# Running the streams' tokens ahead of the two prompt halves in a fused encoder layer

### What does this kernel compute?

```python
def layer_forward(x, cache_k, cache_v, cache_conv, ...):
    xn = rms_norm(x, g_mix)
    q, k, v, c, gt = jnp.split(xn @ w_in, SPLITS, axis=-1)     # 7168 columns
    ...
    # prompt: block-causal differential attention; streams: over cache and new keys
    o = diff_attend(q, k, v, lam, mask)
    attn_out = o @ w_attn_out
    conv_out, conv_state = conv_branch(c, hist, w_dw, ...)     # GLU, depthwise conv of width 31, LayerNorm, swish, matmul
    h = x + (ga * attn_out + gc * conv_out) @ w_out
    y = h + peer(rms_norm(h, g_ffn), w_pq, sub_keys, expert_u, expert_v)
    return y, k, v, conv_state

def peer(...):                                                 # per token: 8 heads x 16 experts
    q = (xt @ w_pq)...; s = q . sub_keys; ts, ti = top_k(s, 16); best_s, best_j = top_k(sums, 16)
    u = expert_u[idx]; act = gelu(u . xt); w = softmax(best_s) * act
    return jnp.einsum('thk,thkd->td', w, expert_v[idx])
```

### What was edited?

The groups run in another order: streams (group 0), first prompt half (`EARLY`, 1), second prompt half (`LATE`, 2). The tiles of the expert part follow: tile 0 is the streams', 1 to 4 the prompt's. The tables by group are reordered, except `DVE_TAPS`, which stays by position: the streams now have 14 of the 31 taps on VectorE and 17 on TensorE, the first prompt half 7 and 24. The conv history of the streams is loaded at the start; it lies in `kT`, so the first prompt half waits for its store before it writes keys. The free slots come at another time: four (in `v` and `kT`) late in the second prompt half's front, in place of two in the middle of the kernel and two later.

```diff
-T_OF = (256, 256, STREAMS * NEW)
-NT = (2, 2, 1)
-FIRST_ROW = (0, 256, PROMPT)
-FIRST_TILE = (0, 2, 4)
+T_OF = (STREAMS * NEW, 256, 256)
+NT = (1, 2, 2)
+FIRST_ROW = (PROMPT, 0, 256)
+FIRST_TILE = (0, 1, 3)
 GROUPS = 3
-LIVE = 2
+LIVE, EARLY, LATE = 0, 1, 2
...
 DVE_TAPS = (14, 7, 7)
...
-COST_GLU = (7, 7, 5)
-COST_CONV = (5, 5, 4)
-COST_ATTEND = (5, 6, 6)
-COST_ONORM = (1.5, 1.5, 1)
+COST_GLU = (5, 7, 7)
+COST_CONV = (4, 5, 5)
+COST_ATTEND = (6, 5, 6)
+COST_ONORM = (1, 1.5, 1.5)
...
-    grown = [(item_of(marks["attended", 1] + 9), 2), (item_of(marks["attended", LIVE] + 12), 2), (item_of(marks["routed", LIVE] + 12), 3)]
+    grown = [(item_of(marks["attended", LATE] + 12), 4), (item_of(marks["routed", LATE] + 12), 3)]
...
         for at in range(W_RING):
             load(at)
+        sp.dma_start(us_r, hist).then_inc(hist_in, 16)
...
+                if g == EARLY:
+                    sp.wait_ge(k_stored, 16)
...
-            if b == 2 and g == LIVE:
-                sp.wait_ge(p_ps, 64)
-                sp.wait_ge(k_stored, 16)
-                sp.dma_start(us_r, hist).then_inc(hist_in, 16)
...
+            if i == 4 and g == EARLY:
+                act.wait_ge(conv_added, DT * (LIVE + 1))
+                act.wait_ge(c_stored, 16)
```

More of the change, by code:

```diff
@@ L33, with half_of, group_of @@
 NKEYS = 128
-T_OF = (256, 256, STREAMS * NEW)
-NT = (2, 2, 1)
-FIRST_ROW = (0, 256, PROMPT)
-FIRST_TILE = (0, 2, 4)
+T_OF = (STREAMS * NEW, 256, 256)
+NT = (1, 2, 2)
+FIRST_ROW = (PROMPT, 0, 256)
+FIRST_TILE = (0, 1, 3)
 GROUPS = 3
-LIVE = 2
+LIVE, EARLY, LATE = 0, 1, 2
+def half_of(g):
+    return g - EARLY
+def group_of(tile):
+    return max(g for g in range(GROUPS) if tile >= FIRST_TILE[g])
 DVE_TAPS = (14, 7, 7)
@@ L381, in encoder @@
     kT_s = xn_r[:, 1024:2048].rearrange("p (h t) -> p h t", h=HEADS)
-    m_of = [u_r[:, 0:2048].rearrange("p (c t) -> p c t", c=DT)] * 2 + [qo_r[:, 1024:2048].rearrange("p (c t) -> p c t", c=DT)]
+    m_of = [qo_r[:, 1024:2048].rearrange("p (c t) -> p c t", c=DT)] + [u_r[:, 0:2048].rearrange("p (c t) -> p c t", c=DT)] * 2
     bd_r = u_r[:, 0:2048]
@@ L519, in _ @@
     def _(pool):
-        nc.gpsimd.memset(u[:, :, 0:HIST], 0.0).then_inc(hist_zero, 1)
         def free(m):
@@ L533, in free @@
             elif SLOT[m] >= FIRST_SLOTS + 2:
-                pool.wait_ge(conv_added, GROUPS * DT)
-                pool.wait_ge(c_stored, 32)
+                pool.wait_ge(p_ps, 64)
+                pool.wait_ge(k_stored, 32)
             elif SLOT[m] >= FIRST_SLOTS:
                 pool.wait_ge(p_out, 32)
-                pool.wait_ge(v_stored, 32)
+                pool.wait_ge(v_stored, 48)
         for i in range(GATHERS):
@@ L700, in attend_prompt @@
         def attend_prompt(g, k):
-            base = 16 * g
+            base = 16 * half_of(g)
             def logits(n):
                 h, t = divmod(n, 2)
-                keys_n = (2 * g + t + 1) * P
+                keys_n = (2 * half_of(g) + t + 1) * P
                 if n == 0:
@@ L721, in turn @@
                     pe.wait_ge(p_pTs, base + n)
-                for c in range(2 * g + n % 2 + 1):
+                for c in range(2 * half_of(g) + n % 2 + 1):
                     last = nc.tensor.transpose(p_T[:, c * P:(c + 1) * P], probs[n % 2][:, 0, c * P:(c + 1) * P], ident)
@@ L727, in weighted @@
                 h, t = divmod(n, 2)
-                tiles = 2 * g + t + 1
+                tiles = 2 * half_of(g) + t + 1
                 pe.wait_ge(p_pTs, base + n + 1)
@@ L731, in weighted @@
                 if t == 0:
-                    pe.wait_ge(p_done, 8 * g + h)
+                    pe.wait_ge(p_done, 8 * half_of(g) + h)
                 for c in range(tiles):
@@ L759, in lnsum @@
             else:
-                pe.wait_ge(p_done, HEADS * (g + 1))
+                pe.wait_ge(p_done, HEADS * (half_of(g) + 1))
             aux_free(a)
@@ L865, in conv @@
                     pe.wait_ge(hist_in, 16)
-                elif g == 0:
+                elif g == EARLY:
                     pe.wait_ge(hist_zero, 1)
@@ L958, in qk_out @@
             else:
-                dst = kT[:, h:h + 2, g * T:(g + 1) * T]
+                dst = kT[:, h:h + 2, half_of(g) * T:(half_of(g) + 1) * T]
             nc.scalar.activation(dst, bank(n)[:, 0:2 * T].rearrange("p (h t) -> p h t", h=2), ACT.Copy, scale=col(C_GQ + i // 4)).then_inc(blk_act, 1)
@@ L968, in values_out @@
             n = block_number(g, V + i)
-            first = 2 * g
-            if i == 0 and g == LIVE:
-                act.wait_ge(hx_stored[3], 32)
+            first = 2 * half_of(g)
             act.wait_ge(blk_ps, n + 1)
@@ L980, in values_out @@
                 act.dma_start(k_s, xn_r[:, 1024:2048]).then_inc(k_stored, 16)
-            if i == 3 and g == 1:
+            if i == 3 and g == LATE:
                 act.wait_ge(head_ready, 8 * (g + 1))
@@ L1017, in attend_prompt @@
         def attend_prompt(g, k):
-            base = 16 * g
+            base = 16 * half_of(g)
             if k < 16:
-                n = (2 * g + k % 2 + 1) * P
+                n = (2 * half_of(g) + k % 2 + 1) * P
                 exp_and_log()
@@ L1029, in attend_prompt @@
                 c = k - 2
-                n = (2 * g + c % 2 + 1) * P
+                n = (2 * half_of(g) + c % 2 + 1) * P
                 act.wait_ge(p_pT, base + c + 1)
@@ L1063, in onorm @@
                 else:
-                    act.wait_ge(p_done, 8 * (g + 1))
+                    act.wait_ge(p_done, 8 * (half_of(g) + 1))
             if h < HEADS:
@@ L1141, in search @@
             if piece == 0:
-                stored = 8 * (tile // 2) + h
+                stored = 8 * group_of(tile) + h
                 act.wait_ge(sc_stored[stored % 2], 16 * (stored // 2 + 1))
@@ L1179, in gather @@
                 act.wait_ge(y_done, tile)
-                act.dma_start(y_s if tile == TILES else y_p[(tile - 1) * P:tile * P, :], uv[SLOT[h_item(tile - 1)]][:, 0:D]).then_inc(y_stored, 16)
+                act.dma_start(y_s if tile == 1 else y_p[(tile - 2) * P:(tile - 1) * P, :], uv[SLOT[h_item(tile - 1)]][:, 0:D]).then_inc(y_stored, 16)
         @front.part
@@ L1196, in conv @@
         def conv(g, j, part):
-            if j == DT - 1 and part == TAP_PARTS - 1 and g == 1:
+            if j == DT - 1 and part == TAP_PARTS - 1 and g == LATE:
                 act.wait_ge(blk_dve, emptied(block_number(g, GLU + 7)))
@@ L1231, in norm @@
             if g == LIVE:
-                dve.wait_ge(aux_ps, AUX * g)
                 nc.vector.memset(bd_r, 0.0).then_inc(bd_zero, 1)
@@ L1246, in glu_out @@
                 dve.wait_ge(hist_in, 16)
-            if j == 0 and g == 0:
-                dve.wait_ge(hist_zero, 1)
-            if j == 0 and g == 1:
+            if j == 0 and g == EARLY:
+                dve.wait_ge(aux_ps, AUX * g)
+                nc.vector.memset(u[:, :, 0:HIST], 0.0).then_inc(hist_zero, 1)
+            if j == 0 and g == LATE:
                 did(nc.vector.tensor_copy(u[:, :, 0:HIST], tails))
@@ L1291, in conv @@
                 settled()
+            if j == 0 and part == 0 and g == EARLY:
+                dve.wait_ge(hist_zero, 1)
+                dve.wait_ge(v_stored, 16)
             for k in range(DVE_TAPS[g] * part // TAP_PARTS, DVE_TAPS[g] * (part + 1) // TAP_PARTS):
@@ L1299, in conv @@
                     nc.vector.scalar_tensor_tensor(dst, src, w, dst, ALU.mult, ALU.add).then_inc(tap, 1)
-            if j == DT - 1 and part == TAP_PARTS - 1 and g == 0:
+            if j == DT - 1 and part == TAP_PARTS - 1 and g == EARLY:
                 nc.vector.tensor_copy(tails, u[:, :, 256:256 + HIST]).then_inc(tail_kept, 1)
@@ L1399, in merge_out @@
             T = T_OF[g]
-            if j == 0 and g == 0:
+            if j == 0 and g == EARLY:
                 dve.wait_ge(tail_kept, 1)
-            elif j == 0 and g == 1:
-                dve.wait_ge(c_stored, 16)
+            elif j == 0 and g == LATE:
+                dve.wait_ge(c_stored, 32)
             dve.wait_ge(blk_act, emptied(n - 1))
```

### What does the profiler show before the change?

The page is one execution under the profiler, slowest core; times in us unless marked ns, Lnnn a source line. Parts: engine busy times, 40 slices in busy tenths (PEclk is TensorE's granted clock), DMA queues, the critical chain, the costliest instruction groups (busy, mean ns, idle before and its releaser), DMA issues.

```text
span 2626.6 us, 30003 instructions
## 1 busy us (share of the span) xinstructions
PE 1794.8 (68%) x10772; PEld 1218.2 (46%) x10772; DVE 1459.4 (56%) x4012; ACT 716.9 (27%) x1607; POOL 730.1 (28%) x650
## 2 busy tenths in 40 slices
PE   8998898468995767798777676778656433233333
PEld 7877686346663544476555454556544100000000
DVE  1048101346556867666544357887345776577764
ACT  1245301022345654521112135654111100011000
POOL 0000000213332423342222233334222544344442
PEclk9999998789997988899888787877887655566655
DMA  4420245878998877999999999999999999999996
GB/s 168 144 96 1 95 145 190 342 302 349 420 421 340 330 260 284 373 411 421 417 372 364 383 420 411 386 393 406 377 407 422 420 421 420 366 421 421 421 421 280
DMA packets 134851, 882.75 MB, mean 336 GB/s; under 512 B 16688, under 2 KB 23216, under 8 KB 32304
## 3 DMA queue, kind: packets, MB, share of 16 engines
q0 software_dynamic: 92880, 673.75, 63.4%
q1 hardware_dynamic: 24448, 171.37, 17.0%
q10 hardware_dynamic: 17376, 35.72, 3.9%
HBM read 860.80 MB, written 19.98 MB: 335 GB/s over the span
## 4 chain that ended last, share of the span: by engine, by line
PE 42%; DMA 38%; DVE 8%; issue 5%; ACT 3%; POOL 2%; ACTq 0%; SPq 0%; DVEq 0%; POOLq 0%; another core or an unknown queue 0%
DMA uv<-in_exp_uv,idx 25%; PE psum L580 17%; PE psum L856 10%; PE psum L876 6%; PE psum L594 3%; DMA kT<-in_exp_uv,idx 3%; DMA v<-in_exp_uv,idx 2%; POOL uv L554 2%; DMA xs<-hx 2%; DVE uv L1521 2%; DMA scs<-work 1%; DMA srch<-scs 1%; DMA w<-in_wts 1%; ACT L899 1%; DMA w<-in_exp_uv,idx 1%
## 5 line engine op out<-in xcount | busy, mean ns | idle before, releaser
L554 POOL DMA_INDIRECT uv<-in_exp_uv,idx x490 | 559.7, 1142 | 1544.2 <-PE psum L856 926.7
L1521 DVE CUSTOM_DVE_ANT_0 uv<-uv,xs 128x1024 f32<-128x1024 f32 x490 | 594.2, 1223 | 419.6 <-DMA uv<-in_exp_uv,idx 381.8
L856 PE MATMUL psum<-uv,wst 128*32 128x512 f32 x1960 | 425.7, 857 | 404.1 <-DVE wst L1498 376.7
L580 PE MATMUL psum<-xn,w 128*128 128x256 f32 (+1 forms) x3072 | 596.2, 354 | 19.7 <-DMA w<-in_wts 15.9
L580 PEld LDWEIGHTS psum<-xn,w 128*128 128x128 f32 x3072 | 518.7, 197 | 119.4 <-issue 46.5
L856 PEld LDWEIGHTS psum<-uv,wst 128*32 128x32 f32 x1960 | 74.9, 137 | 583.7 <-DVE wst L1498 426.0
L1173 ACT ACTIVATE small<-small 128x4 f32<-128x4 f32 x160 | 32.8, 205 | 801.8 <-DVE small L1521 795.2
L856 PE MATMUL psum<-v,wst 128*32 128x512 f32 x296 | 145.0, 898 | 59.9 <-DVE wst L1498 59.9
L856 PE MATMUL psum<-kT,wst 128*32 128x512 f32 x148 | 116.4, 973 | 91.8 <-DVE wst L1498 91.2
L899 ACT ACT_TABLE_LOAD x122 | 156.5, 1283 | 29.6 <-issue 18.0
L1521 DVE CUSTOM_DVE_ANT_0 v<-v,xs 128x1024 f32<-128x1024 f32 x74 | 90.3, 1222 | 71.4 <-DMA v<-in_exp_uv,idx 54.8
(11 more groups left out here) (174 smaller groups left out, 2413.2 us busy)
## 6 DMA issues: line engine op xcount, KB each, us to landing
w<-in_wts SPq DMA_DIRECT2D x144, 1024.0 KB, 9.5
xs<-hx ACTq DMA_DIRECT2D x80, 128.0 KB, 11.1
w<-in_caches SPq DMA_DIRECT2D x8, 1024.0 KB, 9.9
uv<-in_exp_uv,idx POOLq DMA_INDIRECT x490, 16.6
srch<-scs ACTq DMA_DIRECT2D x40, 128.0 KB
scs<-work ACTq DMA_DIRECT2D x16, 256.0 KB, 8.9
u<-in_keys SPq DMA_DIRECT2D x3, 1024.0 KB, 9.8
hx<-y ACTq DMA_DIRECT2D x5, 512.0 KB, 8.6
```

The source lines that it names most:

```text
L554: nc.gpsimd.indirect_dma_start(out=uv[SLOT[m]], out_offset=None, in_=exp_uv, in_offset=bass.IndirectOffsetOnAxis(ap=idx[k % IDX_RING][:, 4 ...
L580: last = nc.tensor.matmul(bank(n)[:, part * T:(part + 1) * T], wslot[position(n) % W_RING][:, k, part * P:(part + 1) * P], rows_of[:, k, : ...
L856: last = nc.tensor.matmul(psum[32 * j:32 * j + 32, s, :], wst[k % 2][:, j, :], uv[SLOT[item_of(4 * k + j)]][:, D + s * 512:D + (s + 1) * 512],
L1521: nc.vector.tensor_tensor_reduce(row, row, xs[:, j, :], 1.0, 0.0, ALU.mult, ALU.add, a_dot[k % 2][:, j:j + 1]).then_inc(dots, 1)
```

### What were the times without the change?

| what | value |
|---|---|
| time of 3 runs, median (lowest to highest) | 2632.6 us (2632.26 to 2634.63) |
| span of the profiled execution | 2626.6 us |
| PE busy | 1794.8 us (68%) |
| DVE busy | 1459.4 us (56%) |
| ACT busy | 716.9 us (27%) |
| POOL busy | 730.1 us (28%) |
| DMA moved | 882.75 MB, mean 336 GB/s |
| of that by the gathers' queue | 673.75 MB |
| chain that ended last | PE 42%, DMA 38%, DVE 8% |
| the 144 weight loads, 1024 KB each | 9.5 us from issue to landing |

### What did the forecast say?

The prediction took the kernel as DMA-bound from 1150 us on, at about 400 GB/s. Fronts ending at 1855 us, the old tail of 566 us and 200 us of added gathers led to 2622 us, range 2565 to 2685.

### What happened to the run time?

The edit hardly moved the run time (+0.27%).

The changed kernel takes 2639.65 us (median of 7 runs, 2635.6 to 2646.12), the kernel before 2632.26 us (7 runs beside them). The ratio is 1.0027, 95% interval 1.0015 to 1.0039: slower by 0.27%. The profiled execution has a span of 2643.6 us, against 2626.6.

A forecast was written before the change was run, and what follows sets the result against it.

The forecast's parts named there:

- the bytes stay: Whole kernel: bytes moved don't change, so the change can win only what it fills of the DMA queue's early gaps.
- The streams' front alone: Start of the changed kernel: estimated 340 us, so gathers start about 125 us earlier.
- the size of the first half's front: First prompt half, run second: 128 gathers over about 465 us, then alone without gathers, 665 us in all.
- 190 us more: End of the first prompt half's front, after its 128 gathers: runs alone at the old first front's pace.
- The 10 us for TensorE's extra taps: First prompt half's front: some 10 us added for the extra taps on TensorE.
- The second half's front: Second prompt half, run third: like the old middle front, 230 gathers in 850 us.
- the tail at 767: After the fronts: about 282 gathers left instead of 208, 74 more at 2.7 us, adding 200 us to 566.
- The first sum: Whole kernel: fronts end 180 us earlier, tail takes 200 us more; a wash, +20.
- second sum: Whole kernel, counting idle DMA at 405 GB/s: 446 us lost before, 440 after, slightly better.
- the shorter drag of gathers on the fronts: Fronts: a gain given no size, taken with both sums to end near no change to a small gain.
- The strongest way to slower: First prompt half lacks gathers for 200 us or more and the streams' front takes 400 us: 2680 us.

### Why the prediction missed

The change had two effects that nearly cancel, and the runs price both. Besides the kernels before and after, two more were timed: the order before with the second tile of the first half held back until the second front has its scores, and the order after with the missing tiles searched from the scores of tiles that are ready (true routes left out, bytes the same). Time in us:

| | one tile open in the front behind the first | a second tile open there |
|---|---|---|
| first prompt half first (the order before) | 2786.65 | 2632.14 |
| streams first (the order after) | 2639.65 | 2510.51 |

Read down, the order alone wins: 147 us with one tile open, 122 us with two. The front of 128 tokens is cheaper and lets the first gather go at 303 us instead of 465 (306 and 467 in the two added kernels). Read across, having just one scored tile costs 129 to 154 us. The change takes both steps at once, from the upper right to the lower left, and 2632 to 2640 us is what is left. So **the main cause of the measured outcome is that the early start was paid back by starvation**: the streams give one tile, its 128 gathers are issued by 754 us, and none follows until 1024 us. This moved 63 of GpSimd's DMAs into the tail, in which only gathers are left, at some 2.75 us each (+175 us), against fronts that end 158 us earlier.

Step by step:

- That the bytes stay and only the fill of the DMA queue can change: right. Both kernels move 882.75 MB, and both tails run at 399 GB/s. At 405 GB/s these bytes take 2180 us; of the span of the kernel before 446 us are missing fill (time beyond that), of the span after 463.
- The streams' front alone was put at 340 us until the first gather. It took 303, so this term was 37 us too long (its end, with gathers beside it, is at 396 us).
- **The step that failed is the size of the first half's front**: 465 us with gathers and then "190 us more" alone, 665 with the extra taps. The first part took 452 us, but the part without gathers 269, so 721 in all. The prediction names no row for its 190. It is near what the weave's cost units give: behind the 128th gather 42% of a front's units are left, and 42% of the first front's 465 us is 197. Costs are no times. In the trace of the kernel before, the same part of the first front, from the convolution's end to the first gather, took 211 us (254 to 465 us), and the changed kernel has it at 232 (792 to 1024; no run explains the 21 us between), with another 37 of the convolution ahead of it. A cut of the old first front at that point would have shown before the change that 190 is too little. The 10 us for TensorE's extra taps were about right: without them that front was 8 us shorter.
- The second half's front was put at 850 us and took 863; the tail at 767 and took 756. With these, the sum goes from 2622 to 2643 us of span: -37 + 56 + 13 - 11 = +21. The second half's front of the kernel before was read as ending near 1315 us, 20 us behind its store of h; by its last query copy it ends at 1397. That moved time between two fronts of the kernel before and left the sum as it was.
- **The first sum has a gap, and the sign of the forecast hangs on it.** As a difference (fronts 180 us earlier, tail 200 us longer) it gave +20 us; added up from its pieces, 1855 + 566 + 200, it gives 2621, within 1 us of the forecast. The two disagree because the kernel before, in the same pieces, is 2035 + 566 = 2601 us and not 2626: its fronts are counted to 2035 us and its tail from 2060, and the 25 us between are in neither. For a time below the one before, the prediction otherwise had only the 6 us of its second sum and "the shorter drag of gathers on the fronts", a term without a size: the part with gathers took 452 us for the 465 allowed and the second half's front 863 for 850, so nothing came of it. The +20 was near the measured +17 partly by luck: the fronts ended 158 us earlier and not 180, the tail grew by 175 us and not 200.
- The second sum, 440 us of missing fill against 446, was 170 for the streams' front, 170 for the first half's, 90 for the second half's and 10 for the tail. At the same cuts they measured 141, 232, 79 and 11 us, 463 in all: the first half's front is again the term that was too small.
- The strongest way to slower that it named, the first half's front running dry for 200 us or more together with a streams' front of 400 us, came true in its first half: 269 us dry. The streams' front took 303 us to the first gather, and so the loss stayed small.
- Not seen at all: how densely the gathers lie in the front matters, not just how many. With the same tile's gathers spread over nearly the whole of the first half's front, the kernel took 2622.72 us, 0.3% under the kernel before: 40 DMAs fewer up to the end of the convolution saved 50 us (1.25 us each), and 36 more behind it cost 1 us. Next to nothing is the price there only while they lie thin: with a second tile open, 101 DMAs in that part took 356 us, where 48 took 284. The crowding is what makes the difference between a small loss and a small gain.
- The split of the taps, which stayed with the position of the group, is not the cause: with it moved along with the groups the kernel took 2643.49 us, no less than the 2639.65 of the changed kernel.

What stays open: what makes a gather cost 1.25 us where they are crowded. DMA share (0.87 against 0.71) and VectorE (243.60 against 180.75 us busy) both fell when the gathers were thinned out, and no run parts them. The kernel with the second tile open in the new order used repeated routes, so its 2510.51 us is an estimate of what an unstarved weave would give, not a time to be had by a reordering alone; it is the order before with its second tile held back (+154 us, true routes) that prices starvation without this doubt. The moment at which more slots come free also changed with the order and was not varied by itself. No cost of it shows in the rows: the second half's front took 812 us with 230 DMAs against 823 with 229, and a DMA in the tail 2.75 us against 2.74.

### What carries over to other kernels?

When a stage that produces work for a bounded resource is moved ahead, count two things: when the first piece comes, and whether the pieces it brings last until the next producer is done. Here both were worth 120 to 155 us and had opposite signs. Size a part of a stage from the trace at the same instructions, not from the scheduler's cost units; cut the time before into the same pieces as the forecast and see that they add up to it; and if the pieces can't last, spread them thin over the stage.

### What did the runs show of the hardware?

The same gather, 1 MB in 128 rows, cost between next to nothing and 2.75 us of span: 2.75 in the tail (DMA share 0.98) and 1.0 to 1.25 as a mean over the gathers added to a prompt half's front or its first part. Beside the gates, projections and output blocks the price went by density: 36 more of them cost 1 us where the share rose from 0.47 to 0.79 (12 to 48 DMAs in some 284 us), and 53 more on top cost 72 us, where it rose to 0.96. Indirect gathers kept the core's DMA engines at 419 to 423 GB/s over whole slices of 66 us.

The granted clock of TensorE was 0.60 of full speed in the tail, a mean nearer to the lower of its two levels (1.2 of 2.4 GHz), where it has only the gathers' small matmuls, against 0.86 to 0.90 in the three fronts of the changed kernel. It was busy for 262 of the tail's 756 us while the DMA share was 0.98, so the traces show no cost of it there.
